# State-space groups: sums of log decays spread by DMA, exponents a chunk ahead, three products moved to GpSimd

**Profile.** The page is one execution under the profiler, slowest core; times in us unless marked ns, Lnnn a source line. Parts: engine busy times, 40 slices in busy tenths (PEclk is TensorE's granted clock), DMA queues, the critical chain, the costliest instruction groups (busy, mean ns, idle before and its releaser), DMA issues. The chain is left out here.

```text
span 2837.1 us, 32762 instructions
## 1 busy us (share of the span) xinstructions
PE 2677.7 (94%) x12810; PEld 2187.3 (77%) x12810; DVE 1646.8 (58%) x2373; ACT 727.3 (26%) x1335; POOL 797.7 (28%) x804
## 2 busy tenths in 40 slices
PE   6999999999999999999999999999999898879994
PEld 5888887777778888888888789888888677666663
DVE  4343468888855545555455556553443567657766
ACT  2101125555521101121011245421001145432322
POOL 1111121121112111121111258711111311035774
PEclk9999999999999999999999999999999899979997
DMA  3333332222224435445344400023333353148995
GB/s 103 98 98 98 97 94 71 67 67 67 67 72 130 142 112 148 127 125 149 112 142 135 148 16 1 1 85 97 97 98 97 78 74 54 30 143 286 328 323 196
DMA packets 439323, 317.35 MB, mean 112 GB/s; under 512 B 33841, under 2 KB 403842, under 8 KB 438914
## 3 DMA queue, kind: packets, MB, share of 16 engines
q1 hardware_dynamic: 417048, 274.31, 33.2%
q10 hardware_dynamic: 15498, 32.54, 3.7%
q0 software_dynamic: 6624, 8.41, 0.9%
HBM read 314.67 MB, written 16.25 MB: 117 GB/s over the span
## 5 line engine op out<-in xcount | busy, mean ns | idle before, releaser
L227 POOL TENSOR_SCALAR w_hi<-w_lo_exact 128x1024 fp32r<-128x1024 f32 x369 | 413.1, 1120 | 1809.0 <-DMA w_lo_exact<-in_ffn_w_gate 407.4
L242 PE MATMUL bank<-h_hi,w_hi 128*128 128x512 f32 x1992 | 790.8, 397 | 25.2 <-DVE h_lo L314 12.0
L243 PE MATMUL bank<-h_lo,w_hi 128*128 128x512 f32 x1992 | 778.5, 391 | 0.0
L244 PE MATMUL bank<-h_hi,w_lo 128*128 128x512 f32 x1992 | 778.3, 391 | 0.0
L234 DVE TENSOR_TENSOR w_lo<-w_lo_exact,w_hi 128x1024 fp32r<-128x1024 f32 x369 | 456.2, 1238 | 129.0 <-POOL w_hi L227 128.0
L242 PEld LDWEIGHTS bank<-h_hi,w_hi 128*128 128x128 f32 x1992 | 375.9, 189 | 113.2 <-issue 22.7
L243 PEld LDWEIGHTS bank<-h_lo,w_hi 128*128 128x128 f32 x1992 | 376.2, 189 | 79.5 <-issue 3.6
L244 PEld LDWEIGHTS bank<-h_hi,w_lo 128*128 128x128 f32 x1992 | 375.8, 189 | 79.2
L242 PE MATMUL bank<-g_hi,w_hi 128*128 128x512 f32 x704 | 273.9, 389 | 0.0
L243 PE MATMUL bank<-g_lo,w_hi 128*128 128x512 f32 x704 | 273.9, 389 | 0.0
L244 PE MATMUL bank<-g_hi,w_lo 128*128 128x512 f32 x704 | 273.9, 389 | 0.0
(11 more groups left out here) (485 smaller groups left out, 3797.8 us busy)
## 6 DMA issues: line engine op xcount, KB each, us to landing
w_lo_exact<-in_ffn_w_gate SPq DMA_DIRECT2D x88, 512.0 KB, 3.8
w_lo_exact<-in_ffn_w_up SPq DMA_DIRECT2D x88, 512.0 KB, 4.0
w_lo_exact<-in_ssm_w_in SPq DMA_DIRECT2D x48, 512.0 KB, 3.9
mod_w<-in_w_mod ACTq DMA_DIRECT2D x48, 512.0 KB, 3.8
e_lo_exact<-in_w_gate SPq DMA_DIRECT2D x46, 512.0 KB, 8.6
e_lo_exact<-in_w_up SPq DMA_DIRECT2D x46, 512.0 KB
e_lo_exact<-in_w_down SPq DMA_DIRECT2D x46, 512.0 KB, 5.3
w_lo_exact<-in_ffn_w_down SPq DMA_DIRECT2D x32, 512.0 KB, 3.7
```

What stands on the lines that cost most here:

```text
L227: ge.tensor_scalar(k.w_hi[:, u % SLOTS, :], k.raw[:, u % SLOTS, :], 1.0, 0.0, ALU.mult, ALU.add).then_inc(*k.up("w hi", u))
L242: te.matmul(k.bank[bank][:, :], hi, x_hi, start=first, stop=False)
L243: te.matmul(k.bank[bank][:, :], hi, x_lo, start=False, stop=False)
L244: return te.matmul(k.bank[bank][:, :], lo, x_hi, start=False, stop=stop)
```

**Old kernel.**

- median of 3 runs: 2830.47 us (2827.75 to 2834.74)
- span of the profiled execution: 2837.1 us
- TensorE busy (PE): 2677.7 us, 94%
- VectorE busy (DVE): 1646.8 us, 58%
- ScalarE busy (ACT): 727.3 us, 26%
- GpSimd busy (POOL): 797.7 us, 28%

**Task.**

```python
def step(state, inp):
    xc, dtc, bc, cc = inp
    acs = jnp.cumsum(dtc * a, axis=1)
    seg = acs[:, :, None] - acs[:, None, :]
    decay = jnp.exp(jnp.where(mask, seg, -jnp.inf))
    cb = jnp.einsum("blgn,bsgn->blsg", cc, bc)
    xdt = xc * dtc[..., None]
    y_diag = jnp.einsum("blsg,blsgr,bsgrp->blgrp", cb, decay, xdt)
    y_off = jnp.einsum("blgn,bgrpn->blgrp", cc, state) * jnp.exp(acs)[..., None]
    decay_to_end = jnp.exp(acs[:, -1:] - acs)
    new_state = (state * jnp.exp(acs[:, -1])[..., None, None]
                 + jnp.einsum("bsgn,bsgr,bsgrp->bgrpn", bc, decay_to_end, xdt))
    return new_state, y_diag + y_off
```

**Patch.** The running sums `acs_t` (32 heads x 512) are stored to a DRAM tensor once. For each chunk a DMA reads four rows of it back, spread over 128 partitions, into one of two buffers (`acs_b`), in place of the four products with `ident_2` into bank 4; the rounding of the sums and the taking of their rests for these products go. VectorE makes `seg` for the next chunk, and ScalarE its exponent, before the step is over; the exponent of the sums (`ec`) is left out for chunk 0. The C product (`cte`), the state's decay and the rests of y go from VectorE to GpSimd, which then splits one weight unit per step. The tiles, the semaphores' sharing and the setup of `acs_s` and `ident_2` are cut from the diff below.

```diff
 def ssm_sync(k):
-    for u in range(k.unit_at["ssm"], k.unit_at["ffn01"]):
+    se = k.se
+    for u in range(k.unit_at["ssm"], ssm_unit(k, 1, 2)):
         load_unit(k, u)
+    se.wait_ge(*k.at("acs", NT - 1))
+    se.dma_start(k.acs_rows[:, :], k.acs_t).then_inc(*k.up("acs stored", 0, 16))
+    se.wait_ge(*k.at("acs stored", 0))
+    for c in range(2):
+        ssm_sums_sync(k, 0, c)
+    for g in range(GROUPS):
+        for n in range(6):
+            if g + 1 < GROUPS or n < 3:
+                load_unit(k, ssm_unit(k, g + 1, n + 2))
+            if n < 2:
+                ssm_sums_sync(k, g, n + 2)
+            elif n >= 4 and g + 1 < GROUPS:
+                ssm_sums_sync(k, g + 1, n - 4)
+    for u in range(ssm_unit(k, GROUPS, 5), k.unit_at["ffn01"]):
+        load_unit(k, u)
+
+
+def ssm_sums_sync(k, g, c):
+
+    se = k.se
+    if g or c >= 2:
+        before = (g, c - 2) if c >= 2 else (g - 1, c + 2)
+        se.wait_ge(*k.at("seg", before))
+        if before[1]:
+            se.wait_ge(*k.at("ec", before))
+    sums = k.acs_rows[g * HG:(g + 1) * HG, span(c)]
+    se.dma_start(k.acs_b[:, c % 2, :, :], sums.partition_broadcast(P)).then_inc(*k.up(f"acs load {c % 2}", (g, c), 16))
 
 
 def ssm_pool(k):
...
     ge.wait_ge(*k.last("pick"))
     ge.affine_select(out=k.pick[:, :], in_=k.pick[:, :], compare_op=ALU.not_equal, fill=1.0, base=-(P - 1), pattern=[[0, P]],
                      channel_multiplier=1).then_inc(*k.up("pick", 1))
-    u = k.unit_at["ssm"] + 2
+    split_pool(k, k.unit_at["ssm"] + 2, ssm_unit(k, 1, 3))
     for g in range(GROUPS):
-        last = ssm_unit(k, g + 2, 1) + 1 if g + 1 < GROUPS else k.unit_at["ffn01"] + 2
-        split_pool(k, u, last)
-        u = last
-        if g + 1 < GROUPS:
-            ge.wait_ge(*k.at("gate square", (g, 1)))
-            ge.tensor_tensor(k.lt[:, :, :], k.lt[:, :, :], k.seg[:, :, :], ALU.add).then_inc(*k.up("gate added", g))
+        for s in range(6):
+            if s == 0 and g:
+                ssm_output_pool(k, g - 1)
+            if 2 <= s <= 3:
+                ge.wait_ge(*k.at("Y", (g, s - 1)))
+                ge.wait_ge(*k.at("state", (g, s - 2)))
+                decay = k.cd_all[:, s - 1, g * HG:(g + 1) * HG].unsqueeze(2).broadcast_to([P, HG, HEAD_P])
+                ge.tensor_tensor(k.state[:, :, :], k.state[:, :, :], decay, ALU.mult).then_inc(*k.up("state decayed", (g, s - 1)))
+            if 1 <= s <= 3:
+                ge.wait_ge(*k.at("ec", (g, s)))
+                if s > 1:
+                    ge.wait_ge(*k.at("Y", (g, s - 1)))
+                elif g:
+                    ge.wait_ge(*k.at("y scaled", (g - 1, 1)))
+                ge.tensor_tensor(k.cte[:, :, :], k.ec, k.grp[:, g % 2, 3, span(s)].unsqueeze(1).broadcast_to([P, HG, P]), ALU.mult).then_inc(*k.up("cte", (g, s)))
+            if g + 1 < GROUPS or s < 2:
+                split_pool(k, ssm_unit(k, g + 1, s + 3), ssm_unit(k, g + 1, s + 4))
+            if s == 4 and g + 1 < GROUPS:
+                ge.wait_ge(*k.at("gate square", (g, 1)))
+                ge.tensor_tensor(k.lt[:, :, :], k.lt[:, :, :], k.seg[:, :, :], ALU.add).then_inc(*k.up("gate added", g))
+    ssm_output_pool(k, GROUPS - 1)
+    split_pool(k, ssm_unit(k, GROUPS, 5), k.unit_at["ffn01"] + 2)
+
+
+def ssm_output_pool(k, g):
+    ge = k.ge
+    for j in range(2):
+        ge.wait_ge(*k.at("y hi", (g, j)))
+        ge.tensor_tensor(k.y_lo[:, 2 * g + j, :], k.yy[:, j, :], k.y_hi[:, 2 * g + j, :].bitcast(F32), ALU.subtract).then_inc(*k.up("y lo", (g, j)))
 
 
 def ssm_unit(k, g, n):
...
     te.wait_ge(*k.at("taken", (0, 3)))
     matmul_unit(k, ssm_unit(k, 0, 5), [1], k.h)
     te.wait_ge(*k.at("decay set", 0))
-    te.wait_ge(*k.at("acs rest", 0))
     for g in range(GROUPS):
         for s in range(6):
             if 1 <= s <= 4:
...
     grp = k.grp[:, g % 2]
     if g or c:
         before = (g, c - 1) if c else (g - 1, NT - 1)
-        te.wait_ge(*k.at("ec", before))
         te.wait_ge(*k.at("nat", before))
         te.wait_ge(*k.at("xde", before))
         te.wait_ge(*k.at("lt", before))
-    for h in range(HG):
-        ins = te.matmul(k.bank[4][:, span(h)], k.ident_2[:, g * HG + h:g * HG + h + 1].broadcast_to([2 * SSM_HEADS, P]), k.acs_s[:, span(c)], start=True, stop=True)
-    ins.then_inc(*k.up("ACS", (g, c)))
     te.wait_ge(*k.at("silu", (g, 3)))
     for n in range(2):
         te.transpose(k.bank[2][:, span(n)], grp[:, n, span(c)], k.ident[:, :])
...
     softplus_scalar(k, k.dt_tmp[0], k.dt_tmp[1], k.z_t, k.at("dt z", 0), "dt")
     ssm_take_scalar(k, 0, 0)
     ssm_take_scalar(k, 0, 1)
-    ae.wait_ge(*k.at("acs", NT - 1))
-    ae.activation(k.acs_s[0:SSM_HEADS, :], k.acs_t, ACT.Copy).then_inc(*k.up("acs split", "rounded"))
     ae.preload_act_table(ACT.Silu)
     ssm_silu_scalar(k, 0, 0)
     ssm_take_scalar(k, 0, 2)
...
         for s in range(6):
             if s in (0, 2, 3):
                 exp_tables(k)
+            if s == 0:
+                ssm_exp_scalar(k, g, 0)
             if s < 4:
-                ae.wait_ge(*k.at("seg", (g, s)))
-                ae.activation(k.seg[:, :, :], k.seg[:, :, :], ACT.Exp).then_inc(*k.up("decays", (g, s)))
-                if g or s:
-                    ae.wait_ge(*k.at("lt", (g, s - 1) if s else (g - 1, NT - 1)))
-                    if s != 1:
-                        ae.wait_ge(*k.at("cte", (g, s - 1) if s else (g - 1, NT - 1)))
-                ae.activation(k.ec, k.bank[4][:, :].rearrange("p (a b) -> p a b", a=HG), ACT.Exp).then_inc(*k.up("ec", (g, s)))
+                if s:
+                    if s > 1:
+                        ae.wait_ge(*k.at("cte", (g, s - 1)))
+                    elif g:
+                        ae.wait_ge(*k.at("cte", (g - 1, NT - 1)))
+                    ae.activation(k.ec, k.acs_b[:, s % 2, :, :], ACT.Exp).then_inc(*k.up("ec", (g, s)))
                 ae.wait_ge(*k.at("B", (g, s)))
                 if g or s:
                     ae.wait_ge(*k.at("BX", (g, s - 1) if s else (g - 1, NT - 2)))
                 ae.activation(k.nat[:, :], k.bank[3][:, 0:P], ACT.Copy).then_inc(*k.up("nat", (g, s)))
+                if s < 3:
+                    ssm_exp_scalar(k, g, s + 1)
                 if s == 0 and g:
                     ssm_output_scalar(k, g - 1)
             if s == 4:
...
         residual_scalar(k, "ssm", m, "ffn01")
 
 
+def ssm_exp_scalar(k, g, c):
+    ae = k.ae
+    ae.wait_ge(*k.at("seg", (g, c)))
+    ae.activation(k.seg[:, :, :], k.seg[:, :, :], ACT.Exp).then_inc(*k.up("decays", (g, c)))
+
+
 def ssm_output_scalar(k, g):
     ae = k.ae
     for j in range(2):
...
     u0 = k.unit_at["ssm"]
     split_vector(k, u0 + 2)
     ve.wait_ge(*k.at("x", (("ffn00", 1), KD - 1)))
-    for e in range(2):
-        rows = slice(e * SSM_HEADS, (e + 1) * SSM_HEADS)
-        ve.tensor_copy(k.ident_2[rows, :], k.ident[rows, rows]).then_inc(*k.up("doubled", "ident"))
     ve.memset(k.u[:, :, 0:CONV_K - 1], 0.0).then_inc(*k.up("taken", "margin"))
     ve.wait_ge(*k.at("inverse rms", "ssm"))
     ve.wait_ge(*k.at("unit", u0))
...
     ssm_convolve_vector(k, 0, 0)
     ssm_take_vector(k, 0, 2)
     split_vector(k, u0 + 5)
-    ve.wait_ge(*k.last("acs"))
-    ve.wait_ge(*k.at("acs split", "rounded"))
-    ve.tensor_tensor(k.acs_s[SSM_HEADS:2 * SSM_HEADS, :], k.acs_t, k.acs_s[0:SSM_HEADS, :].bitcast(F32), ALU.subtract).then_inc(*k.up("acs rest", 0))
     ssm_convolve_vector(k, 0, 1)
     ssm_take_vector(k, 0, 3)
     ve.wait_ge(*k.at("turned", "dt"))
...
     u0 = ssm_unit(k, GROUPS, 0)
     for g in range(GROUPS):
         for s in range(6):
+            if s == 0:
+                ssm_seg_vector(k, g, 0)
+            if s < 4:
+                ssm_decays_vector(k, g, s)
             if 1 <= s <= 3:
                 ssm_state_vector(k, g, s - 1)
-            if s < 4:
-                ssm_decays_vector(k, g, s)
+            if s < 3:
+                ssm_seg_vector(k, g, s + 1)
             if s == 0 and g:
                 ssm_output_vector(k, g - 1)
             if s == 4:
...
         ins.then_inc(*(k.up("conv", (g, n)) if i == CONV_K - 2 else k.up("conv step", (g, n, i))))
 
 
-def ssm_decays_vector(k, g, c):
-    ve = k.ve
-    heads = slice(g * HG, (g + 1) * HG)
-    bank4 = k.bank[4][:, :].rearrange("p (a b) -> p a b", a=HG)
-    ve.wait_ge(*k.at("ACS", (g, c)))
+def ssm_seg_vector(k, g, c):
+    ve = k.ve
+    ve.wait_ge(*k.at(f"acs load {c % 2}", (g, c)))
     if c:
         ve.wait_ge(*k.at("lt", (g, c - 1)))
     elif g:
         ve.wait_ge(*k.at("gate sum", g - 1))
     for h in range(HG):
-        ve.scalar_tensor_tensor(k.seg[:, h, :], bank4[:, h, :], k.acs_n[:, c, g * HG + h:g * HG + h + 1], k.future, ALU.subtract, ALU.add).then_inc(*k.up("seg", (g, c)))
+        ve.scalar_tensor_tensor(k.seg[:, h, :], k.acs_b[:, c % 2, h, :], k.acs_n[:, c, g * HG + h:g * HG + h + 1], k.future, ALU.subtract, ALU.add).then_inc(*k.up("seg", (g, c)))
+
+
+def ssm_decays_vector(k, g, c):
+    ve = k.ve
```

(21 more changed lines are left out.)

**Effect.** The kernel needs nearly the same time, 0.46% less.

| | before | after |
|---|---|---|
| median of 17 runs each | 2834.74 us (2827.75 to 2842.79) | 2823.37 us (2814.38 to 2829.94) |
| ratio, 95% interval | | 0.9954 (0.9942 to 0.9966) |
| span of the profiled execution | 2837.1 us | 2814.2 us |
| TensorE, VectorE busy | 2677.7, 1646.8 us | 2647.5, 1637.9 us |
| ScalarE, GpSimd busy | 727.3, 797.7 us | 724.1, 874.9 us |

A forecast was written before the change was run, and what follows sets the result against it. The prediction took TensorE to bound the state-space groups. Savings of 18.9 us (products) and 16 us (waits), less 4 us (first chunks) and 1 us (last rests), made 30 us: 2800 us forecast, between 2786 and 2818.

The forecast's parts named there:

- TensorE sets the pace, and time is won only where it does less or waits less: State-space groups: TensorE is busy 45.81 of 48 us for one group, VectorE 41.01, GpSimd 9.98, so TensorE bounds the time.
- The four products leave TensorE: 18.9 us: Each chunk's four products spreading the log decays hold TensorE 0.59 us; removing them over 32 chunks saves 18.9 us.
- TensorE's wait of 16 us for VectorE nearly vanishes: Before the output products, TensorE's wait for VectorE's decay and C products, 2.3 us a group, nearly vanishes: 16 us saved.
- GpSimd has the time: some 9 us a group, far inside its idle time: In each group GpSimd takes on some 9 us of moved operations, 1.288 us per 512 elements against VectorE's 0.684, within idle time.
- Up to 4 us come back at the groups' first chunks: At each group's first chunk TensorE waits longer for ScalarE's norm logarithm: 2.7 us before, up to 4 us lost.
- The last group's rests cost 1 us: In the last group the rests of y become slower on GpSimd, losing about 1 us.
- The named way to a slower kernel: GpSimd's queue runs late, VectorE stalls behind its state decay: 5 us TensorE wait a group, 2851 us; chance of slower 0.08.

**Why the prediction was wrong.**

The pace of the group loop was set by VectorE's queue, with ScalarE's exponent in it, and not by TensorE, and the products moved to GpSimd stretched what stayed on VectorE almost as much as they relieved it: in six whole groups (281.5 us before, 272.3 after) 31.3 us of operations left VectorE and 17.3 us of its waits for ScalarE went, but 38.8 us came back in its conv steps (0.826 to 1.016 us), weight rests (1.251 to 1.504), decay sums (0.343 to 0.457) and gate products (0.725 to 1.003). The net is 9.8 us, and the six groups became 9.2 us shorter. That the kernel became faster, as forecast, is in part luck: the time came out of VectorE's queue, and not from the products that TensorE no longer makes.

**TensorE sets the pace, and time is won only where it does less or waits less.** This step failed. VectorE's 41 us of busy time in a stretch of 48 (a group takes 46.9) looked like slack, but nearly all the rest were waits in the same queue for ScalarE: in six groups of the kernel before, 239.6 us of work, 28.4 of waiting for ScalarE's exponent and 8.4 for the rounded y, of 281.5 us. That alone proves nothing, since work and waits of any engine add up to the time; what counts is who waits for whom. VectorE waited for TensorE once, 1.8 us, and the waits listed for ScalarE were all for VectorE, while TensorE, busy for 270.2 us, waited for VectorE in front of output products (13.6 us at its weight loads). So VectorE and ScalarE kept their pace without TensorE, and TensorE followed.

**The four products leave TensorE: 18.9 us.** They left, with 0.74 us a chunk even more than the 0.59 predicted, but that was not the pace. With the sums by DMA alone the kernel took 2843.15 us, 0.42% longer than before: TensorE's wait for VectorE in front of the output products rose from 13.6 to 24.1 us in six groups, and the decays' sums `seg`, which now read from SBUF in place of PSUM, took 0.430 in place of 0.343 us.

**TensorE's wait of 16 us for VectorE nearly vanishes.** All its waits in front of the output products rose from 16.5 to 23.2 us in six groups. ScalarE's late exponent of the sums stood in front of it in the trace, but was not its cause: with this exponent made a step earlier the kernel took 2822.04 us, six groups 272.4 us, and the wait was 22.4 us, most of it now ended by VectorE.

**GpSimd has the time: some 9 us a group, far inside its idle time.** GpSimd's idle time was there, but its work was not free for VectorE. With idle products put on GpSimd in the kernel before, for which nothing waits, it took 0.61% longer; VectorE's busy time rose by 8.0 us in six groups, and these by 7.6. With the moved products cut to one column in the changed kernel, it took 2800.22 us, 0.9863 of the kernel before where the change reached 0.9954: about 26 us of difference, six groups 253.9 us, VectorE 22.3 us less busy with the same work of its own. That run also takes GpSimd's own time out of the chain; for the C product, the run with the earlier exponent shows that its lateness was not the pace, for the decay and the rests it wasn't tried apart.

The Trainium skill, SBUF — State Buffer, section "Who interferes with whom", states that a VectorE instruction with two SBUF inputs contends with a GpSimd instruction that reads SBUF, and one with at most one SBUF input, outside the 2-port perf modes, does not. The trace agrees: only rows with both tensors in SBUF were stretched, `lt` with one in PSUM stayed at 0.68 us.

**Up to 4 us come back at the groups' first chunks.** The wait for ScalarE's logarithm grew from 2.7 to 4.0 us in six groups, so 1.3 in place of some 4.

**The last group's rests cost 1 us.** Mis-sized: about 2.5 us. GpSimd made the two rests in 3.90 us; TensorE waited 3.3 us for the first and then ran most of the products behind it at the lower of its two clock levels. From the scaling of y to the third output tile it took 6.0 us before the change and 8.4 after, and 5.9 with these rests alone back on VectorE. The lateness itself is near the 1 us: with the sums' exponent a step earlier and the rests still on GpSimd, the same stretch took 6.8 us, at full clock. Another 1.6 us were lost at the group's end ahead of the rests, where TensorE ran at the lower clock from 781.9 us on; the rests have no part in that.

**The named way to a slower kernel**, VectorE stalling behind GpSimd's queue for the state's decay, did not occur: VectorE's sums with the decayed state waited 0.0 us in six groups. GpSimd hurt VectorE by running beside it, not by being late.

What the move did bring: with all three products back on VectorE (and the sums' exponent a step earlier) it took 2838.45 us, against 2822.04 with them on GpSimd. VectorE was equally busy, 246.65 and 246.86 us in six groups; the gain there is the 10.7 us that VectorE waited for the rounded y in front of the rests. In the last group, where VectorE has no conv steps, the products on GpSimd brought 4.6 us more (32.9 against 37.5 us).

**What to carry to other kernels.**

Before calling an engine's idle time slack, look at what its waits are for: two engines that wait only for each other set the pace, and a third that waits for them does not, whatever share of busy time it shows. Work moved from VectorE to GpSimd is paid for, as here, by the VectorE operations that read two tensors from SBUF beside it; put it next to operations that read PSUM, move what takes a wait out of VectorE's queue (here the rests of y, except in the last group, where they stand at the end of the chain), and beware of replacing a PSUM operand by an SBUF one. A saving on TensorE was worth nothing here until the engine that it waits for was faster.

**What the runs showed of the hardware.**

The stretching depends on where the second operand lies: `seg` from PSUM took 334 to 352 ns in all 128 operations, from SBUF with the moved products 335 to 1408 ns, at the same median of 343 and 344. It goes both ways: GpSimd's rests of y took 1752 ns on average, where its one operation on two tensors of that size (the gate's sum) took 1288 ns in the kernel before. The price depends on what meets: 36 idle products of 1536 ns added 8.0 us to VectorE's busy time in all.

At the end of the last group after the change, TensorE's weight loads, 0.19 us elsewhere, took 0.34 us behind a wait of 3.1 us and 0.33 us behind one of 3.3 us. The granted clock there is 0.50, the lower level:

```profile
781.90:785.00 3.10, 3.09 (x5) 1.52 (x5) 0.00 (x0) 1.26 (x1) 0.00 (x0) 0.50 0.03 5
...
793.00:795.30 2.30, 2.30 (x7) 1.72 (x7) 0.00 (x0) 0.00 (x0) 0.00 (x0) 0.50 0.00 0
```

In the kernel before, a wait of 3.0 us at the first of these places was followed by loads of 0.19 us at a granted clock of 1.00. Why the clock fell after the change was not tried.
